# Memory's transfer issued behind the eleventh weight chunk, its high and low parts made later, and products added ahead of low parts

## The edit

The issue of memory's transfer (`mem_cols`, 1 MB) moves from behind chunk 7 to behind chunk 10. ScalarE rounds the first half of memory after chunk 9's gate (`gate_pair(3, 2)`) and not ahead of it, and makes the high part of chunk 13 already while it passes chunk 10, ahead of memory's second half. VectorE makes the first half of memory's low parts after chunk 9. In each `past` of VectorE ahead of chunk 13, products that are due are added before the low part is made as well as after it.

```diff
--- before.py
+++ after.py
@@ -426,10 +426,10 @@
             for c in range(0, 3):
                 load(c)
             sp.dma_start(param[:], params).then_inc(param_loaded, 16)
-            for c in range(3, 8):
+            for c in range(3, 11):
                 load(c)
             sp.dma_start(mem_cols[:], mem_t).then_inc(mem_cols_loaded, 16)
-            for c in range(8, 20):
+            for c in range(11, 20):
                 load(c)
             sp.dma_start(mem_rows[:], mem).then_inc(mem_rows_loaded, 16)
             for c in range(20, CHUNKS - 8):
@@ -570,9 +570,9 @@
             gate_a_rows(0)
             past(pair_at("val", 2), 2)
             row_past("g_a", 1, 0, 2)
+            gate_pair(3, 2)
             mem_round(range(KB // 2))
-            gate_pair(3, 2)
-            row_past("g_a", 1, 1, 2)
+            row_past("g_a", 1, 1, 3)
             gate_a_rows(1)
             mem_round(range(KB // 2, KB))
             past(pair_at("val", 3), 3)
@@ -753,6 +753,8 @@
 
             def past(c, ahead):
 
+                if c < CHUNK_AT["k", 0, 0]:
+                    add_products(products_by(c - 1))
                 split_to(c + ahead)
                 add_products(products_by(c - 1))
                 taps(conv_steps(c)[1])
@@ -847,8 +849,8 @@
             row_past("g_a", 0, 1, 2)
             glu_pair(2, 1)
             row_past("g_a", 1, 0, 2)
+            past(pair_at("gate", 3), 1)
             mem_rest(range(KB // 2))
-            past(pair_at("gate", 3), 1)
             row_past("g_a", 1, 1, 2)
             mem_rest(range(KB // 2, KB))
             glu_pair(3, 2)
```

## The computation

```python
u = rmsnorm(h, norm_g[l])
proj = jnp.einsum("bsd,de->bse", u, w_in[l])
(b_a, c_a, xin_a, z_a, val_b, gate_b, z_b, q_x, z_x, g_a, g_b, g_x) = jnp.split(proj, SPLIT_POINTS, axis=-1)
...
yb = val_b * jax.nn.sigmoid(gate_b)
yb = causal_dwconv(yb, conv_b_w[l]) + conv_b_b[l].astype(yb.dtype)     # 31 taps
yb = jax.nn.silu(layernorm(yb, ln_b_g[l], ln_b_b[l]))
yb = jnp.einsum("bsc,cd->bsd", jax.nn.silu(z_b) * yb, w_out_b[l])
mem_n = rmsnorm(mem, mem_norm_g[l])                                    # mem: 256 rows x 1024
yx = memory_cross_attention(q_x, mem_n, w_kv[l])                       # k, v = mem_n @ w_kv
...
merged = sigmoid(g_a) * ya + sigmoid(g_b) * yb + sigmoid(g_x) * yx
h = h + jnp.einsum("bsd,de->bse", merged, w_o[l])
return rmsnorm(h, final_g)
```

## The kernel as it stood

| | |
|---|---|
| time, median of 3 runs | 282.56 us (282.13 to 282.61) |
| time of the profiled execution | 282.33 us |
| its span, slowest core (7) | 280.6 us (all cores 278.0 to 280.6) |
| granted TensorE clock, mean of each core | 0.985 to 0.990 |
| busy: PE, DVE, ACT | 265.4, 224.6, 213.1 us |
| 40 to 60 us: PE, DVE, ACT busy; clock; DMA | 18.29, 13.90, 16.91 us; 1.00; 333 GB/s |
| 60 to 80 us: PE, DVE, ACT busy; clock; DMA | 15.99, 18.08, 18.24 us; 0.91; 342 GB/s |
| 80 to 100 us: PE, DVE, ACT busy; clock; DMA | 19.11, 15.60, 19.37 us; 1.00; 334 GB/s |
| 100 to 120 us: PE, DVE, ACT busy; clock; DMA | 20.00, 18.97, 18.21 us; 1.00; 335 GB/s |

### One profiled run, no edit

How to read it: one execution, slowest core, us unless ns; L and a number is a source line. 1 busy time by engine, 2 the same in 40 slices (tenths; PEclk the granted TensorE clock), 3 DMA queues, 4 the chain that set the end, 5 groups by cost and what they waited for, 6 DMA issues and landing times.

```text
span 280.6 us, 4160 instructions; the slowest of 8 cores (278.0 to 280.6 us)
## 1 busy us (share of the span) xinstructions
PE 265.4 (95%) x1554; PEld 232.5 (83%) x1554; DVE 224.6 (80%) x263; ACT 213.1 (76%) x349; POOL 0.7 (0%) x6
## 2 busy tenths in 40 slices
PE   7899998985999899999999999999999999999992
PEld 7799996865999799999999888888887888888892
DVE  0632417888994999999889999888959999999973
ACT  2333548969999999799998995459899887767363
POOL 0000000000000000000000000000000000000000
PEclk9999999997999999999999999999999999999997
DMA  6999999999999999999999996446989999999001
GB/s 159 312 309 334 335 332 341 336 335 347 343 325 339 335 338 328 339 317 352 326 333 335 343 320 250 154 150 207 300 264 294 297 311 343 320 348 303 13 0 75
DMA packets 11540, 80.24 MB, mean 286 GB/s; under 512 B 1280, under 2 KB 1408, under 8 KB 2048
## 3 DMA queue, kind: packets, MB, share of 16 engines
q1 hardware_dynamic: 11520, 79.98, 86.4%
HBM read 79.45 MB, written 0.52 MB: 285 GB/s over the span
## 4 chain that ended last, share of the span: by engine, by line
PE 50%; ACT 19%; DMA 11%; DVE 10%; issue 5%; SPq 3%; DVEq 0%; ACTq 0%
PE main L1064 12%; DMA raw<-weights 11%; PE main L1058 11%; PE main L1059 11%; PE main L1091 10%; ACT w_hi L490 7%; ACT tap_products L477 6%; DVE w_lo L750 5%; SPq L423 2%; PE turn L1116 1%; ACT conv_b L663 1%; DVE conv_b L723 1%; PE main L1132 1%; PE main L1126 1%; PE main L1127 1%
## 5 line engine op out<-in xcount | busy, mean ns | idle before, releaser
L750 DVE TENSOR_TENSOR w_lo<-raw,w_hi 128x2048 fp32r<-128x2048 f32 x56 | 126.9, 2283 | 23.2 <-ACT w_hi L490 23.2
L490 ACT ACTIVATE w_hi<-raw 128x2048 fp32r<-128x2048 f32 x56 | 106.0, 1907 | 15.1 <-DMA raw<-weights 8.5
L477 ACT ACTIVATE tap_products<-glu,param 128x128 f32<-128x128 f32 x184 | 57.5, 389 | 4.0 <-DVE conv_b L723 4.0
L1091 PEld LDWEIGHTS main<-u,raw 128*128 128x128 f32 x448 | 56.0, 190 | 1.0
L1091 PE MATMUL main<-u,raw 128*128 128x130 f32 (+1 forms) x448 | 56.5, 284 | 0.0
L1058 PE MATMUL main<-w_hi,u_hi 128*128 128x512 f32 x128 | 52.2, 408 | 1.4 <-ACT w_hi L490 1.4
L1059 PE MATMUL main<-w_hi,u_lo 128*128 128x512 f32 x128 | 50.5, 394 | 0.0
L1064 PE MATMUL main<-w_lo,u_hi 128*128 128x512 f32 x128 | 35.6, 399 | 1.7 <-DVE w_lo L750 1.7
L723 DVE TENSOR_TENSOR conv_b<-conv_b,tap_products 128x512 f32<-128x512 f32 x46 | 31.6, 686 | 3.7 <-DVE conv_b L723 2.6
L1064 PEld LDWEIGHTS main<-w_lo,u_hi 128*128 128x128 f32 x128 | 23.6, 188 | 9.1 <-DVE w_lo L750 3.7
L1058 PEld LDWEIGHTS main<-w_hi,u_hi 128*128 128x128 f32 x128 | 24.0, 188 | 6.7 <-ACT w_hi L490 1.3
(11 more groups left out here) (174 smaller groups left out, 316.6 us busy)
## 6 DMA issues: line engine op xcount, KB each, us to landing
raw<-weights SPq DMA_DIRECT2D x72, 1024.0 KB, 11.6
mem_cols<-mem_t SPq DMA_DIRECT2D x1, 1024.0 KB, 30.9
mem_rows<-mem SPq DMA_DIRECT2D x1, 1024.0 KB, 27.1
x_and_gains<-x_t SPq DMA_DIRECT2D x1, 640.0 KB, 6.4
x_res<-x_own SPq DMA_DIRECT2D x1, 512.0 KB, 9.4
final_gain<-final_g SPq DMA_DIRECT2D x1, 512.0 KB, 14.4
out<-out_rows SPq DMA_DIRECT2D x2, 256.0 KB, 2.2
param<-params SPq DMA_DIRECT2D x1, 148.0 KB, 14.3
```

What stands on the lines that cost most here:

```text
L477: act.activation(tap_products[:, g % PRODUCT_SLOTS, b, :], window, ACT.Copy, scale=weight).then_inc(tap_multiplied, 1)
L490: act.activation(w_hi[:, m % HI_SLOTS, :], raw[:, n % RAW_SLOTS, :], ACT.Copy).then_inc(hi_done, 1)
L750: dve.tensor_tensor(w_lo[:, n % RAW_SLOTS, :], raw[:, n % RAW_SLOTS, :], w_hi[:, m % HI_SLOTS, :].bitcast(F32), ALU.subtract).then_inc(lo_ ...
L1091: last = pe.matmul(into[:, b, :], raw[:, c % RAW_SLOTS, cols], rows[:, at, first:WIN], start=at == 0 and b == 0, stop=at == KB - 1 and b = ...
```

## Timing with the edit

Faster: a run takes 1.0% less time than it did.

The changed kernel takes 279.49 us (279.10 to 280.63, four runs) against 282.59 us before (282.13 to 282.89, four runs): ratio 0.9895, 95% interval 0.9868 to 0.9922, so 3.1 us less. The profiled execution took 279.1 us; its slowest core (5) spans 277.3 us, against 280.6 us (core 7) before. Executions in which some cores ran for long at a lower granted clock are left out of all comparisons here, which leaves three runs of the second experiment, four of the fourth, two of the fifth and one of the sixth.

The account below looks back on a forecast made before the run. Transfers bound the kernel first, then ScalarE's program order up to 90.6 us, then TensorE alone. Keys 3.8 us earlier, containing 1.3 at chunk 8, and the ScalarE-bound stretch about 4.0 earlier gave -4.0 us: 278.5 us, between 276.9 and 280.6.

Parts of the forecast that it names:

- chunk 8 lands 3.1 us earlier and both gaps at it close: With memory's transfer behind it, chunk 8 lands at about 38.3 us, not 41.4; TensorE's two gaps there go: 1.3 us.
- the slot wait goes and the keys start at 62.4 us: ScalarE's 2.44 us wait for a product slot goes; key matmuls start at about 62.4 us instead of 66.18: 3.8 us.
- the sum: Total of -4.0 us: the ScalarE-bound stretch up to 90.6 us moves by about 4.0, the keys' 3.8 containing the 1.3.
- The pause ahead of the keys, "some 2.5 us": TensorE's pause left before the keys, some 2.5 us, may still lower the clock; nothing was counted for it.
- the stretch up to 90.6 us that ScalarE bounds moves by 4.0 us, and TensorE passes all of that on: ScalarE passes chunk 14's high part at 63.8 us, not 67.8; the stretch moves about 4.0 us and full TensorE keeps it.
- TensorE as the only bound: Behind the low part that starts at 90.59 us, the chain of waits follows TensorE alone.

Follow-up runs that it names:

- the second experiment: The kernel before, with only VectorE's products added ahead of the low parts: 279.04, 278.93 and 278.45 us, ratio 0.9874.
- the fourth: The changed kernel with chunk 13's high part made again behind memory's second half: 281.39, 281.05, 280.07 and 280.05 us, ratio 0.9944.
- the fifth: The kernel before with memory's transfer behind chunk 10 and products added ahead of low parts, memory's parts in the old order: 278.82 and 279.10 us.
- the sixth: The changed kernel with chunk 13's high part behind memory's second half, and ScalarE rounding four chunks ahead instead of five: 277.75 us.

## Afterwards

### Why the prediction was right in size and wrong in one step

The prediction gave 278.5 us (276.9 to 280.6), 4.0 us less than before; measured were 279.49 us, 3.1 us less. In what follows a chunk is a megabyte of weights, of which ScalarE makes a high part (rounding it) and VectorE a low part; the keys are the first matmuls that need the transferred memory, made in two halves, and the high part of chunk 13.

**The main cause, shown.** The kernel became faster because the first key matmul starts earlier: on the slowest core at 62.69 us instead of 66.18, and the slowest core's span fell by 3.3 us. The rest behind the keys kept its length: 277.3 - 62.69 = 214.6 us against 280.6 - 66.18 = 214.4 us. The keys wait for memory's second half and chunk 13's high part, the end of a queue in ScalarE's program order, and that queue had two idle times in it: the landing of chunk 8, and a 2.44 us wait for a product slot that VectorE frees late because it makes a low part first. Adding the products first, two lines and nothing else, removes that slot wait and by itself gives the whole gain (279.04, 278.93 and 278.45 us, ratio 0.9874).

**Step: chunk 8 lands 3.1 us earlier and both gaps at it close. Right.** Its rounding starts at 38.15 us (38.3 forecast), the 1.08 and 0.26 us of idle TensorE are gone, and chunks 12 and 13 land at 53.59 and 56.96 us (53.9 and 57.1 forecast).

**Step: the slot wait goes and the keys start at 62.4 us. Right to 0.3 us.** They start at 62.69.

**What the sum did not say: the parts overlap.** With the adds alone the keys start at 62.75 us, although TensorE still idled 1.39 us at chunk 8. With the transfer alone the kernel took 280.22 us (0.9927), the slot wait untouched. With all but the adds it took 279.56 us (0.9907). Each part takes its share from the same queue, whose end then runs into the landing of chunk 13 (ScalarE waits 1.46 us for it) and the rounding put ahead of memory's second half.

**The pause ahead of the keys, "some 2.5 us": wrong.** By the prediction's own terms it should have been 1.3 us: 3.81 us, less the 3.8 us that the keys gain, plus the 1.3 us that TensorE's work ahead of them gains; 2.5 us is what the pause would lose. Measured were 3.32 us. TensorE's work ahead of the keys ended 3.0 us earlier (59.37 us instead of 62.38) and not 1.3, so the gain at the keys left the pause nearly as it was, and the clock low behind it.

**The step that failed: the stretch up to 90.6 us that ScalarE bounds moves by 4.0 us, and TensorE passes all of that on.** The first half came true: the low part at 90.59 us starts at 86.36 us, 4.2 us earlier, and so is ScalarE past chunk 14's high part (its next work starts at 63.52 us instead of 67.75). But the matmuls that use that low part start only 3.24 us earlier (89.69 us, 92.93 before): on the slowest core ScalarE no longer sets the time there; TensorE does. Three terms give its balance: keys 3.49 us earlier; the first key chunk 1.23 us longer (8.30 us to the next chunk's first matmul, 7.07 before), since the clock stayed at its lower level of 1.2 GHz for 5.7 us behind the pause instead of 3.1 us; and TensorE's 0.89 us wait at 92 us gone. 3.49 - 1.23 + 0.89 = 3.15 us. The prediction had named the clock and put nothing down for it; that is the term it mis-sized. The clock differs from core to core: after pauses of 1.84 and 2.64 us two cores were granted a mean of 1.00 in the stretch from 60 to 80 us, after 2.22, 2.62, 2.65 and 3.29 us four others 0.91, and after 3.09 and 3.32 us the two slowest 0.83. The two lengths of a matmul of 256 columns in the trace, a start every 0.21 us and then every 0.12 us, are the two levels of 1.2 and 2.4 GHz. The Trainium skill says in "TensorE: Matmul & The Clock Gate", Part 1: The HAM clock gate, that "the default state is throttled, and activity releases the throttle"; this trace agrees: the starts come every 0.21 us right behind the pause, and every 0.12 us once TensorE has worked through it for 5.7 us.

What the lower clock alone cost is not separated. On the two cores whose clock stayed at 1.00 TensorE waits 1.2 to 1.3 us for low parts at 70 and 87 us instead, and it comes to the copy of q, a later step of ScalarE that it needs, 93.5 to 93.6 us behind its first key matmul, against 94.3 and 94.4 us on the two slowest: 0.7 to 0.9 us. But one of the two then waits 0.70 us for that copy, and on the slowest core the copy was ready only 0.07 us ahead of its use. So a clock that stayed up might have bought no more than that there.

**A second limit, which the prediction did not see.** From 90.6 us on it took TensorE as the only bound. Even before the change the chain that ended last goes back to ScalarE and VectorE between 175 and 216 us, which did no harm as that stretch moved along; but between 90 and 157 us a new limit came up. There ScalarE rounds chunks five ahead and stops in program order until they land, and the stream was already full (335 GB/s before and 337 after from 100 to 120 us, share 1.00), so chunks do not land earlier because TensorE is ahead. Between 90 and 125 us seven of eight cores had no such wait before the change (the other 0.8 us), and after it all have them, 3.0 to 4.4 us. The copy of q, due at 157 us, had 1.9 us to spare on every core; after the change three cores wait for it and three more have under 0.1 us left. With chunk 13's high part put back behind memory's second half the keys of the slowest core started at 61.47 us, but TensorE then waited 1.90 us for the copy of q and the kernel took 280.05 to 281.39 us. With ScalarE rounding four chunks ahead in that same kernel the wait was gone, the copy had 1.9 us to spare, and it took 277.75 us (one run). So the change has used up what room there was: the early rounding of chunk 13 costs 1.2 us at the keys, and taking it back gains nothing at the end.

**What stays open.** The kernel with the transfer and the adds alone took 278.82 and 279.10 us although TensorE waits there 1.84 us for the copy of q as well, over a microsecond less than the one with chunk 13 put back. In the two profiled executions the slowest cores differ by 2.5 us: 1.2 us at the keys, and 1.3 us behind the wait for q, where the clock fell to 0.92 and 0.91 in the latter and stayed at 1.00 in the former. The other runs of the two were not profiled. Why one pause drops the clock and another of the same length does not was not tried. Nor was the new order of memory's parts without the rest, or four chunks ahead with the adds alone.

### What to carry to other kernels

Where several waits lie on one engine's program order ahead of the same consumer, don't add up their cures: find what the queue's end runs into next, here a landing, and price each cure alone; here two lines gave what the whole change gave. When a front stage is pulled forward under a transfer stream that is already full, everything that rounds or copies ahead of need can start to wait for landings in order; look how much room the copies due later have (here 1.9 us at 157 us) before pulling further, and try a shorter look-ahead to get it back. If the work ahead of a pause gets earlier as well, the pause stays, and it can cost part of the next stage at the half clock on top of its own length, here 1.2 us of TensorE's time: work out the pause that is left and put a term down for it.

### What the hardware showed that was not expected

The same pause cost different cores different amounts: 1.84 to 3.32 us of idle TensorE ahead of the keys, in one execution, left the granted clock of the stretch from 60 to 80 us at 1.00, 0.91 or 0.83, and not in the order of the pauses (2.64 us: 1.00, 2.22 us: 0.91; 3.29 us: 0.91, 3.09 us: 0.83). Before the change the pause was 3.8 us on all eight cores, and it left 0.91 on five of them and 0.83 on three. With pauses of 0.8 us ahead of the keys, in the kernel with the adds alone, the granted clock from 60 to 80 us was 1.00 on all eight cores.
